# Routed experts: a block's four output stores issued from ScalarE's queue in place of GpSimd's

**Trace summary.** How to read it: one execution, slowest core, us unless ns; L and a number is a source line. 1 busy time by engine, 2 the same in 40 slices (tenths; PEclk the granted TensorE clock), 3 DMA queues, 4 the chain that set the end, 5 groups by cost and what they waited for, 6 DMA issues and landing times.

```text
span 2716.5 us, 36972 instructions
## 1 busy us (share of the span) xinstructions
PE 1997.9 (74%) x14519; PEld 1246.4 (46%) x14519; DVE 1475.8 (54%) x3358; ACT 487.3 (18%) x816; POOL 1192.8 (44%) x1389
## 2 busy tenths in 40 slices
PE   6989577688496875588946388848599978777763
PEld 4676464435054451356523076333287645444431
DVE  3876899743784286763562696892136232221213
ACT  2203211021111410104410111210113111111101
POOL 2211356665665766765665655675500012121212
PEclk9999788899798986899968689869799989989877
DMA  9996699999999999999999999999854568999996
GB/s 355 352 353 231 245 336 406 409 386 372 396 403 409 405 407 408 389 409 399 384 396 342 372 340 365 375 401 384 336 185 145 231 248 362 411 427 410 405 427 274
DMA packets 239703, 970.70 MB, mean 357 GB/s; under 512 B 28029, under 2 KB 30181, under 8 KB 227271
## 3 DMA queue, kind: packets, MB, share of 16 engines
q0 software_dynamic: 193696, 696.80, 66.6%
q1 hardware_dynamic: 39568, 265.32, 24.2%
q10 hardware_dynamic: 6296, 6.57, 0.7%
HBM read 951.92 MB, written 16.68 MB: 357 GB/s over the span
## 4 chain that ended last, share of the span: by engine, by line
DMA 32%; PE 31%; DVE 15%; POOL 11%; issue 8%; ACT 2%; SPq 1%; POOLq 0%; DVEq 0%
DMA arena<-in_peer_v_dram,arena 11%; POOL arena L465 10%; PE psum L212 9%; DMA y_slots<-arena 9%; PE psum L802 7%; DVE arena L477 6%; PE psum L572 5%; DMA arena<-in_peer_u_dram,arena 4%; DMA arena<-in_w_up_dram 4%; PE psum L815 2%; DMA arena<-in_ada_w_dram 1%; DVE arena L678 1%; PE psum L2554 1%; DMA arena<-in_hgrn_w_in_dram 1%; DMA arena<-in_w_in_dram 1%
## 5 line engine op out<-in xcount | busy, mean ns | idle before, releaser
L477 DVE CUSTOM_DVE_ANT_0 arena<-arena,psum 128x1024 f32<-128x1024 f32 x512 | 595.9, 1215 | 105.9 <-DMA arena<-in_peer_u_dram,arena 104.3
L465 POOL DMA_INDIRECT arena<-in_peer_v_dram,arena x512 | 497.8, 972 | 305.1 <-PE psum L572 147.4
L465 POOL DMA_INDIRECT arena<-in_peer_u_dram,arena x512 | 493.8, 964 | 267.0 <-issue 138.6
L572 PE MATMUL psum<-arena 128*32 128x512 f32 x2048 | 317.4, 750 | 232.6 <-DMA arena<-in_peer_v_dram,arena 229.2
L212 PE MATMUL psum<-arena 128*128 128x256 f32 (+3 forms) x1664 | 385.1, 393 | 53.1 <-DVE arena L2101 14.7
L802 PE MATMUL psum<-arena 128*128 128x256 f32 x1664 | 384.9, 394 | 38.6 <-DMA arena<-in_hgrn_w_in_dram 13.9
L802 PEld LDWEIGHTS psum<-arena 128*128 128x128 f32 x1664 | 326.3, 198 | 101.4 <-issue 22.2
L212 PEld LDWEIGHTS psum<-arena 128*128 128x128 f32 x1664 | 295.9, 198 | 145.3 <-issue 55.9
L2629 POOL DMA_DIRECT2D y_slots<-arena x188 | 93.5, 497 | 397.6 <-DVE arena L2615 373.1
L572 PEld LDWEIGHTS psum<-arena 128*32 128x32 f32 x2048 | 68.8, 125 | 427.1 <-issue 414.3
L2554 PE MATMUL psum<-arena 128*32 128x256 f32 x3008 | 193.1, 414 | 66.6 <-DMA arena<-in_w_up_dram 54.1
(11 more groups left out here) (390 smaller groups left out, 2067.5 us busy)
## 6 DMA issues: line engine op xcount, KB each, us to landing
arena<-in_w_gate_dram SPq DMA_DIRECT2D x32, 2048.0 KB, 18.9
arena<-in_w_up_dram SPq DMA_DIRECT2D x32, 2048.0 KB, 23.2
arena<-in_w_down_dram SPq DMA_DIRECT2D x32, 2048.0 KB, 16.1
arena<-in_ada_w_dram POOLq DMA_DIRECT2D x20, 2048.0 KB, 11.1
arena<-in_hgrn_w_in_dram SPq DMA_DIRECT2D x10, 2048.0 KB, 11.6
arena<-in_kv_w_dram POOLq DMA_DIRECT2D x8, 2048.0 KB, 13.4
arena<-in_w_in_dram POOLq DMA_DIRECT2D x7, 2048.0 KB, 16.5
arena<-in_w_in_dram SPq DMA_DIRECT2D x7, 2048.0 KB, 8.0
```

What stands on the lines that cost most here:

```text
L465: pool.indirect_dma_start(RING(n, k), None, (U_TAB, V_TAB)[v], bass.IndirectOffsetOnAxis(ap=at, axis=0))\
L477: last = dve.tensor_tensor_reduce(out=row, in0=row, in1=bank(XB0, 0, D), scale=1.0, scalar=0.0, op0=ALU.mult, op1=ALU.add, accum_out=par_s ...
L572: last = pe.matmul(bank(ACC + half, 0, 512, parts=(32 * g, 32)), lhsT=mem("t", D + (s // 4 % 2) * 512 + (g * GR + s % 4) * 32, 32), rhs=RI ...
```

**Starting point.**

| what | before |
|---|---|
| time, median of 3 runs | 2720.94 us |
| lowest and highest run | 2719.83 and 2724.05 us |
| span of the profiled execution | 2716.5 us |
| mean granted TensorE clock, share of full speed | 0.871 |
| TensorE matmul busy | 1997.9 us (74%) |
| VectorE busy | 1475.8 us (54%) |
| ScalarE busy | 487.3 us (18%) |
| GpSimd busy | 1192.8 us (44%) |
| moved by DMA, mean rate | 970.70 MB, 357 GB/s |

**Computes.**

```python
# for each block of slots that belong to one expert e
xb = xt[tok]
hmid = jax.nn.silu(xb @ w_gate[e]) * (xb @ w_up[e])
y = (hmid @ w_down[e]) * wt[:, None]
# then
out = jnp.zeros((t, d)).at[slot_token].add(ys.reshape(-1, d))
```

**Change tried.** The loop of four stores goes from GpSimd's program into the loop of ScalarE's that computes the activation, behind that activation. ScalarE waits for the eviction of block g, issues its four stores, and turns to the activation of block g + 1. The small loads that count up the semaphore before the loop are one on ScalarE in place of four on GpSimd, and the counts that are waited for fall from 64 more to 16 more accordingly. GpSimd only waits for the last store before it gathers.

```diff
         def experts_act(act):
             n = n_blocks(act)
+
+            act.dma_start(mem("moda", 1536, 64, parts=(0, 1)), A["g_final_2"].rearrange("(a n) -> a n", a=1)[:, 0:64])\
+               .then_inc(sem("y_stored"), 16)
+            act.wait_ge(sem("y_stored"), 16)
+            act.wait_ge(sem("cleared"), 16 * N_CLEAR)
             with act.Fori(0, n) as g:
                 act.wait_ge(sem("gate_up_mm"), g + 1)
                 act.activation(SG, bank(2, 0, P), ACT.Silu).then_inc(sem("silu"), 1)
+                act.wait_ge(sem("y_out"), g + 2)
+                act.sem_inc(sem("step"), 1)
+                for q in range(4):
+                    act.dma_start(y_slots[bass.ds(g * SLOTS, SLOTS), q * 256:(q + 1) * 256], YB(quarter(q)))\
+                       .then_inc(sem("y_stored"), 16)
...
                 dve.wait_ge(sem("y_mm"), g + 1)
-                dve.wait_ge(sem("y_stored"), g * 64 + 64)
+                dve.wait_ge(sem("y_stored"), g * 64 + 16)
                 dve.tensor_copy(YB(), bank(4, 0, 256)).then_inc(sem("y_out"), 1)
 
         def experts_pool(pool):
             n = n_blocks(pool)
-
-            for q in range(4):
-                pool.dma_start(mem("moda", 1536, 64, parts=(0, 1)), A["g_final_2"].rearrange("(a n) -> a n", a=1)[:, 0:64])\
-                    .then_inc(sem("y_stored"), 16)
-                pool.wait_ge(sem("y_stored"), 16 * (q + 1))
-            pool.wait_ge(sem("cleared"), 16 * N_CLEAR)
-            with pool.Fori(0, n) as g:
-                pool.wait_ge(sem("y_out"), g + 2)
-                pool.sem_inc(sem("step"), 1)
-                for q in range(4):
-                    pool.dma_start(y_slots[bass.ds(g * SLOTS, SLOTS), q * 256:(q + 1) * 256], YB(quarter(q)))\
-                        .then_inc(sem("y_stored"), 16)
-            pool.wait_ge(sem("y_stored"), n * 64 + 64)
+            pool.wait_ge(sem("y_stored"), n * 64 + 16)
             pool.sem_inc(sem("step"), 1)
```

**Forecast.** Weight loads and stores take turns as limit, the single output buffer pacing blocks; ten paced rounds at 0.7 us gain 7 us, the later activation loses 1 to 3, the tail gains under 1: about -5 us, 2716 us, range 2700 to 2734.

**Effect.** Run time went up by 2.1%.

| | before | after |
|---|---|---|
| time, median of 5 runs | 2719.83 us | 2780.11 us |
| lowest and highest run | 2719.26 and 2724.05 us | 2765.71 and 2781.21 us |
| span of the profiled execution | 2716.5 us | 2763.6 us |
| first eviction of a block to the last, profiled | 483.3 us | 540.0 us |
| rounds (eviction to eviction) of 9 us or more that end on a store | 32, median 10.9 us | 32, median 12.5 us |

The change makes the kernel slower, by a ratio of 1.0206, interval [1.0185, 1.0228], some 60 us. The profiled execution after is the quickest of its five, and its expert stage happens to start 8.8 us earlier than the one before (first eviction at 2192.74 against 2201.50 us); the stage itself is 56.7 us longer, which is nearly all of the loss.

What follows compares the result with a forecast made beforehand.

Steps and rivals of the forecast that it cites:

- What bounds the stage: Expert stage: weight loads and stores take turns as limit; single output buffer paces blocks, 11.6 us a round; only idle DMA time winnable.
- Quicker wake-up and issues: Stores issued from ScalarE: wake-up shorter by some 0.4 us, issues of about the same length; a round 0.5 to 0.8 us shorter.
- Landing that is no worse: Stores beside weight loads: a store's 32 small rows share the engines with the weights from either queue, so landing is no worse.
- The late activation: ScalarE's next activation starts some 4 us behind the eviction; fits a paced round, but later weight release loses 1 to 3 us.
- How many rounds pay: Expert stage: only idle DMA time can be won back; ten paced rounds at 0.7 us give 7 us.
- The rival named for the other side: ScalarE's stores land 1 us later in some 15 rounds, plus late activation: 2738 us; chance of slower by over 0.2%: 0.27.

**Why the prediction was wrong: a store from ScalarE's queue has more packets, and its issues delay the next activation.**

The forecast was 2716 us, 5 us quicker; the change measured 2780.11 us against 2719.83, a ratio of 1.0206 [1.0185, 1.0228]. A round is the time from the eviction of one block's result into the output buffer to the next; the buffer is free when the block's four stores have landed in DRAM. The main cause is that a block's store makes 12 packets on each DMA engine from ScalarE's queue in place of 8 from GpSimd's, and beside the weight loads each packet waits for one weight packet of 0.613 us; the store lands 2.2 us later (11.09 against 8.90 us behind the first issue), and the next eviction waits for it. Twelve packets alone, with the stores still on GpSimd's queue, cost 49 us; the change cost 60. The second cause is that ScalarE's activation of the next block now stands behind the eviction and the issues.

- **What bounds the stage: right.** The forecast named the single output buffer as the pace of the blocks and idle DMA time as what a change could win back. With two buffers the kernel took 2707.48 us with the stores on ScalarE's queue and 2708.20 us with them on GpSimd's, against 2724.98 us before: with the wait gone the queue no longer matters. After the change the DMA share from 2250 to 2300 us fell from 0.88 to 0.61.
- **Quicker wake-up and issues: right, but outweighed.** The estimate was 0.4 us sooner and issues of the same length (by these terms a round would be 0.4 us shorter, not the 0.5 to 0.8 that the forecast wrote). The issues begin 0.25 us behind the eviction in place of 0.74 and take 1.75 us in place of 2.25. But a block's first packet comes 3.40 us behind the first issue in place of 3.66, and the four added packets cost far more: the last one comes 2.2 us later, so that, less the 0.5 us of the earlier start, the store lands 1.7 us later behind the eviction. Rounds that end on a store grew by 1.5 us.
- **"Landing that is no worse": this step failed.** It took the 32 rows of a store as the same work from either queue. From GpSimd's queue two rows of 1 KB go in one packet of 2048 bytes; from ScalarE's each row is a packet, and both add one of 4 bytes. With the old queue and the old order, and only the stores cut so that an engine has 12 packets, the kernel took 2773.33 us (before 2723.86, 1.0191 [1.0148, 1.0233]), and the last packet came at 11.26 us. With eight stores of 16 rows, 16 packets for each engine from either queue, it came at 13.34 and 13.43 us: the count decides, not the queue. The Trainium skill says in DMA: Bandwidth & Descriptors, section Queues, rings and completion order, that a DMA engine takes turns between queues and changes only at a packet's end. By that, a queue with more and smaller packets waits through more of the other's, and the traces agree: 17.3 weight packets for each engine during a store's landing, against 13.9, which is 3.4 more for four packets more.
- **The late activation: right in kind, mis-sized.** The forecast had the next activation start 4 us behind the eviction, which was measured (4.0 us), and charged 1 to 3 us, because it fits inside a round paced by a store. That holds for the long rounds, which kept 10.8 us (10.9 before) where only this order was changed. It does not hold where a store lands quickly: 8 rounds under 8 us before, 1 after. With GpSimd's stores untouched, and ScalarE only made to wait for the eviction and do five small copies ahead of its next activation, the kernel lost 18 us (2742.72 against 2724.98, 1.0065 [1.004, 1.009]). Taking only the 1.28 us table load out of that path, with the change otherwise as it is, gave a ratio of 1.0143 [1.012, 1.0165] in place of 1.0206.
- **How many rounds pay: mis-sized.** The sum took ten paced rounds at 0.7 us, because the loads filled the engines elsewhere. In fact 32 of the 46 rounds took 9 us or more and ended on a store, and their median rose from 10.9 to 12.5 us. 32 x 1.5 us is 48 us, near the 49 us that 12 packets alone cost. Loads that fill the engines on average do not hide a longer round: blocks release them, so a longer round empties the engines later. From 2350 to 2400 us, where the forecast had read the engines as full, their share fell from 1.01 to 0.90.
- **The rival named for the other side was of the right kind and too small.** It had stores landing later beside the weights, 1 us in 15 rounds and the late activation on top, 2738 us. That time lay above the forecast's own range, which ended at 2734 us. Measured were a store that lands 2.2 us later, 32 rounds, and 18 us for the late activation alone. The row behind it, a load of 512 KB that took 11.6 us, says nothing of small stores: it hardly changed after (10.6 us).

Alone, twelve packets cost about 49 us (40 to 63 by the interval) and the late activation 18 (11 to 25), together 67; the change cost 60 (50 to 62). A round ends on the later of two things, the store of this block and the next block's product with the down weights, which needs the activation, so the two may overlap in part; how the 60 us divide between them was not measured further. With the activation first and the stores behind it, still on ScalarE's queue, the kernel took 2758.18 us. That run settles neither share, since a store then waited 4.4 us for the next activation in the round looked at.

**What to carry to other kernels.**

When small stores run beside large loads, count the packets that each DMA engine gets from them, in the trace's packets by queue: each costs one packet of the other queue, here 0.6 us, whichever queue it comes from, so fewer and larger stores (one of 128 rows in place of four of 32 on GpSimd's queue: 2706.92 us against 2723.86) do more than a cheaper issue. That run left out the order of rows that the gather reads, so a kernel that uses one store must change the gather too; what this costs was not measured. Before work is put on an engine with idle time, look at what that engine does next and who waits for it. A wait for one buffer that paces a stage can also be taken away with a second buffer: 2707 to 2708 us, as much as the one larger store gave, from either queue and with the result unchanged.

**What was not expected of the hardware.**

- The same store is split otherwise by the two kinds of queue: 128 rows of 1 KB went out as 32 packets of 4096 bytes from GpSimd's queue and as 128 of 1024 bytes from ScalarE's. Their last packets came at 5.98 and 9.17 us.
- A packet of 4 bytes, which a store adds on each engine, costs a turn like any other: eight stores of 16 rows, with as many 1 KB packets as one store of 128 rows and seven more of 4 bytes for each engine, landed 4.3 us later from ScalarE's queue (13.43 against 9.17 us), 0.61 us for each. Their issues take longer too, some 4.2 us against 0.3, but are done long before the last packet.
- The down product took 1.90 to 1.93 us where the granted clock was 1.00 (the level of 2.4 GHz) and up to 3.64 us where it was 0.50 (1.2 GHz). It was slower than 2.4 us in 8 of 47 blocks before, in 21 after, and in 20 with twelve packets from GpSimd's queue. Each slow one came after a wait of TensorE, of 2.2 to 6.6 us in the kernel after, but waits of about 3 us were also followed by 1.93 us. The mean granted clock from 2250 to 2300 us was 0.97 before and 0.86 after. A longer wait can thus be paid for twice; what the lower clock adds to the 60 us was not measured apart.
